# An encoder layer with routed experts on one core: the output projection made by column halves, and expert weights issued at the half

### What does this kernel compute?

```python
    branches = jnp.stack([y_dn, y_pool, y_ml], axis=2).astype(h.dtype)
    y = jnp.einsum('bsrm,rmd->bsrd', branches, w_branch)
    gate = jax.nn.sigmoid(gate_pre.reshape(nb, ns, N_BRANCH, D_MODEL))
    merged = jnp.sum(gate * y, axis=2)
    return merged @ w_out                       # 512 x 1024 by 1024 x 1024
...
        h = layer_norm(alpha * h + mix, ln_mix_g[l], ln_mix_b[l])
        ffn = moe_ffn(h, router_w, router_b, moe_w1[l], moe_w3[l], moe_w2[l])
...
    def expert_block(args):
        xblk, e = args
        act = jax.nn.silu(xblk @ w1[e]) * (xblk @ w3[e])   # w1, w3: 1024 x 512
        return act @ w2[e]                                  # w2: 512 x 1024
```

### What was edited?

The order of the eight projections becomes: column half 0 of all four tiles, then column half 1 of all four. Transposes and router products of a tile sit inside the second half's projections. The loads of the kept rows for the merge all go ahead of the second half of `w_out`, and ScalarE and VectorE split that second half after the last merge. The first half's statistics of the layer norm are taken in the first pass. Four weight rooms (2, 3, 8, 9) are issued when the fourth projection is done, and the other six (4, 5, 6, 7, 10, 11) when the eighth is. The wait for the first gathered rows now stands behind all twelve.

```diff
@@ sync engine
-                    if c not in (1, 5):
+                    if c not in (1, KT - 1):
                         continue
                     half = c // 4
                     sp.dma_start(wo[:, half, :, :], ...).then_inc(wo_in[half], 16)
...
-                for t in range(NT):
-                    if t == NT - 1:
-                        sp.wait_ge(out_done, 2 * NT - 1)
-                        first_weights(sp, (2, 3, 8))
-                        sp.wait_ge(out_done, 2 * NT)
-                        first_weights(sp, (4, 5, 6))
-                        wait(sp, S.gathered[0], 16)
-                        first_weights(sp, (7, 9, 10, 11))
-                    else:
-                        sp.wait_ge(h2_ready, t + 1)
-                        sp.dma_start(v["h2_dram"][t * P:(t + 1) * P, :], h2[:, t, :]).then_inc(h2_out, 16)
+                sp.wait_ge(out_done, NT)
+                first_weights(sp, (2, 3, 8, 9))
+                for t in range(NT - 1):
+                    sp.wait_ge(h2_ready, t + 1)
+                    sp.dma_start(v["h2_dram"][t * P:(t + 1) * P, :], h2[:, t, :]).then_inc(h2_out, 16)
+                sp.wait_ge(out_done, 2 * NT)
+                first_weights(sp, (4, 5, 6, 7, 10, 11))
+                wait(sp, S.gathered[0], 16)
@@ TensorE
-                    n = 2 * t + half
+                    n = NT * half + t
+                    if t == 0:
+                        pe.wait_ge(wo_low, 4 * half + 4)
                     if n < 2:
-                        pe.wait_ge(wo_low, 4 * half + 4)
                         pe.wait_ge(part_done, KT - 1 + n)
...
                 for t in range(NT):
                     project(t, 0)
+                for t in range(NT):
+                    project(t, 1, range(4))
                     if t >= 1:
                         turn(t - 1)
                     if t == 2:
                         pe.wait_ge(router_set, 1)
                     if t >= 2:
                         logits(t - 2)
-                    if t < NT - 1:
-                        project(t, 1)
-                    else:
-                        project(t, 1, range(4))
+                    project(t, 1, range(4, 6))
+                    if t == NT - 1:
                         logits(t - 1)
-                        project(t, 1, range(4, KT))
+                    project(t, 1, range(6, KT))
@@ ScalarE
                 for c in range(KT):
                     act.wait_ge(merged_sum, c + 1)
                     act.activation(merged_hi[:, c, :], merged[:, c, :], ACT.Copy).then_inc(merged_high, 1)
...
+                    if c < 4:
+                        weight_high(c)
+                for c in range(4, KT):
+                    weight_high(c)
@@ VectorE
                     if c >= 1:
                         merged_rest(c - 1)
+                    if 1 <= c <= 4:
                         weight_rest(c - 1)
                 merged_rest(KT - 1)
-                weight_rest(KT - 1)
+                for c in range(4, KT):
+                    weight_rest(c)
...
+                def half_stats(t, half):
+                    dve.wait_ge(res_done, NT * half + t + 1)
+                    chain.add(dve.bn_stats(stats[:, t, half, :], h2[:, t, 512 * half:512 * half + 512]))
+
                 for t in range(NT):
                     dve.wait_ge(h_in[t], 16)
                     residual(t, 0)
+                    half_stats(t, 0)
+                for t in range(NT):
                     if t == NT - 1:
                         for before in range(t):
                             router_logits(before)
                     residual(t, 1)
-                    dve.wait_ge(res_done, 2 * t + 2)
-                    for half in range(2):
-                        chain.add(dve.bn_stats(stats[:, t, half, :], h2[:, t, 512 * half:512 * half + 512]))
+                    half_stats(t, 1)
```

More of the change, by code:

```diff
@@ L2129, in turn @@
                 def turn(t):
-                    pe.wait_ge(res_done, 2 * t + 2)
+                    pe.wait_ge(res_done, NT + t + 1)
                     for half in range(2):
@@ L2222, in _, with weight_high @@
             def _(act):
+                def weight_high(c):
+                    ks = slice(2 * (c % 4), 2 * (c % 4) + 2)
+                    if c % 4 == 0:
+                        act.wait_ge(wo_in[c // 4], 16)
+                    act.activation(wo_part[0][:, c // 4, ks, :], wo[:, c // 4, ks, :], ACT.Copy).then_inc(wo_high, 1)
                 for c in range(KT):
```

### Where does the old version spend its time?

How to read it: one execution, slowest core, us unless ns; L and a number is a source line. 1 busy time by engine, 2 the same in 40 slices (tenths; PEclk the granted TensorE clock), 3 DMA queues, 4 the chain that set the end, 5 groups by cost and what they waited for, 6 DMA issues and landing times.

```text
span 1275.1 us, 14911 instructions
## 1 busy us (share of the span) xinstructions
PE 1126.6 (88%) x5666; PEld 820.0 (64%) x5666; DVE 784.2 (61%) x1001; ACT 599.1 (47%) x783; POOL 227.1 (18%) x178
## 2 busy tenths in 40 slices
PE   5999998989999999999899499998888888888864
PEld 4788866767878788877468366665555555555532
DVE  6687753664453543534473687976666666666666
ACT  7353445664414324213230376675555555666633
POOL 1000170013321313220000101112222222222100
PEclk9999999999999999999999599999999999999997
DMA  7323421053122212301662699999999999999971
GB/s 252 100 66 100 165 67 42 25 188 110 55 70 67 59 42 67 83 17 59 237 241 82 271 401 403 404 405 404 406 406 406 407 408 403 405 404 411 409 317 68
DMA packets 98174, 284.71 MB, mean 223 GB/s; under 512 B 8904, under 2 KB 58696, under 8 KB 72880
## 3 DMA queue, kind: packets, MB, share of 16 engines
q1 hardware_dynamic: 92992, 274.94, 57.0%
q0 software_dynamic: 4960, 8.22, 2.0%
q10 hardware_dynamic: 144, 0.52, 0.1%
HBM read 269.13 MB, written 22.56 MB: 229 GB/s over the span
## 4 chain that ended last, share of the span: by engine, by line
PE 36%; DMA 30%; DVE 6%; ACT 2%; issue 2%; SPq 2%; POOLq 0%; DVEq 0%; ACTq 0%
DMA wraw<-in_moe_w 27%; PE fill_ps L1251 10%; PE yb L1890 4%; PE fill_ps L1260 3%; PE hb L2124 2%; PE lv L1309 2%; PE lv L1317 2%; PE hb L1862 2%; PE hb L1863 2%; SPq L1800 1%; DMA wraw<-y_dram 1%; PE yb L2124 1%; DMA wraw<-kept_dram 1%; PE lv L1324 1%; DVE wo_lo L2293 1%
## 5 line engine op out<-in xcount | busy, mean ns | idle before, releaser
L1983 DVE TENSOR_TENSOR wlo<-wraw,whi 128x2048 fp32r<-128x2048 f32 x127 | 287.2, 2286 | 129.2 <-ACT whi L1925 129.1
L1925 ACT ACTIVATE whi<-wraw 128x2048 fp32r<-128x2048 f32 x128 | 241.2, 1909 | 151.2 <-DMA wraw<-in_moe_w 136.2
L1862 PE MATMUL hb<-whi,xs 128*128 128x512 f32 x512 | 214.0, 418 | 33.5 <-DVE wlo L1983 31.8
L1863 PE MATMUL hb<-wlo,xs 128*128 128x512 f32 x512 | 202.8, 396 | 0.0
L1251 PE MATMUL fill_ps<-h_part,gws 128*128 128x512 f32 x576 | 158.6, 416 | 1.8 <-DVE gws L1473 1.8
L1890 PE MATMUL yb<-wraw,act_t 128*64 128x512 f32 x512 | 128.8, 631 | 31.4 <-DMA wraw<-in_moe_w 25.3
L1862 PEld LDWEIGHTS hb<-whi,xs 128*128 128x128 f32 x512 | 97.4, 190 | 90.8 <-DVE wlo L1983 48.7
L370 PE MATMUL pj<-h_part,wsplit 128*128 128x512 f32 x528 | 126.0, 397 | 0.0
L1251 PEld LDWEIGHTS fill_ps<-h_part,gws 128*128 128x128 f32 x576 | 104.7, 191 | 27.1 <-issue 5.5
L370 PEld LDWEIGHTS pj<-h_part,wsplit 128*128 128x128 f32 x528 | 98.9, 188 | 24.5 <-issue 3.4
L1863 PEld LDWEIGHTS hb<-wlo,xs 128*128 128x128 f32 x512 | 97.4, 190 | 17.5
(11 more groups left out here) (416 smaller groups left out, 1758.5 us busy)
## 6 DMA issues: line engine op xcount, KB each, us to landing
wraw<-in_moe_w SPq DMA_DIRECT2D x192, 1024.0 KB, 27.4
h<-in_w_in SPq DMA_DIRECT2D x24, 512.0 KB, 4.7
kTok<-in_w_in SPq DMA_DIRECT2D x6, 1024.0 KB, 5.6
vTok<-in_w_in SPq DMA_DIRECT2D x6, 1024.0 KB, 5.7
h<-in_w_in SPq DMA_DIRECT2D x4, 1024.0 KB, 5.5
h<-in_w_branch SPq DMA_DIRECT2D x16, 256.0 KB, 2.9
y_dram<-state SPq DMA_DIRECT2D x8, 512.0 KB, 6.7
kept_dram<-h SPq DMA_DIRECT2D x16, 256.0 KB, 2.1
```

What stands on the lines that cost most here:

```text
L1862: pe.matmul(bank[:, :], lhs, whi[:, u % NSPLIT, cols], start=(half == 0 and kk == 0), stop=False)
L1863: last = pe.matmul(bank[:, :], lhs, wlo[:, u % NSPLIT, cols], start=False, stop=(half == 1 and kk == 3))
L1925: act.activation(whi[:, u % NSPLIT, :], raw[:, room, :], ACT.Copy).then_inc(S.hi_done.sem, 1)
L1983: dve.tensor_tensor(wlo[:, u % NSPLIT, :], raw[:, room, :], whi[:, u % NSPLIT, :].bitcast(F32), ALU.subtract).then_inc(S.lo_done.sem, 1)
```

### How fast was the old version?

| what | value |
|---|---|
| median of three executions | 1281.48 us (1280.74 to 1281.82) |
| the profiled execution: its time, its span | 1276.94 us, 1275.1 us |
| TensorE, busy share of the span | 88% |
| VectorE, ScalarE, busy share | 61%, 47% |
| DMA, mean over the span | 223 GB/s |
| share of the chain that ended last: TensorE, DMA | 36%, 30% |
| of it, loads of expert weights into `wraw` | 27% |
| mean granted TensorE clock | 0.972 of full |

### What was predicted before the run?

The prediction took the stream of expert weights to bound the kernel and summed -10.8 - 0.8 + 2 + 0.5 = -9.1 us to 1272.4 us, range 1268 to 1279; faster by over 0.2% had 0.87.

### Did it help?

New time over old: 0.996, so close to no change.

The changed kernel takes 1273.49 us (median of 17 executions) against 1279.25 us for the kernel before (17, taken beside it). The ratio of the runs is 0.996 with a 95% interval of 0.9948 to 0.9973: by it 5.1 us less, 3.5 to 6.7. (The two medians as they stand lie 5.8 us apart; the text goes by the ratio.)

A forecast was written before the change was run, and what follows sets the result against it.

The forecast's parts named there:

- What bounds the kernel: The stream of expert weights sets the end: DMA full from 733 us, 2.7 us per unit of 1 MB.
- What moves: Four units (7, 9, 10, 11) go from behind the first gather into idle DMA ahead of it: 10.8 us less.
- What the rooms take back: Units behind the first twelve wait now and then for rooms freed at TensorE's pace: 2 us given back.
- The merge and projection: The projection keeps its work; the earlier merge returns at most TensorE's stall of 0.78 us: 0.8 us less.
- The last store and the gather: The last tile's store shares the queues with six units and may hold the following gather: 0.5 us given back.
- The half clock: TensorE keeps its half clock of 716 to 733 us about one expert longer: 13 us more, about 1285 us; slower 0.04.

### Why was the prediction right in its direction, and nearly twice the measured gain?

The main cause of the measured outcome: the change gives the stream of expert weights a lead of four units of 1 MB, worth 10.8 us, and the stream can't keep it, because a room is filled again only when the experts have used it. In the first experts TensorE's pace decides when. In three stretches of 16 us, from 8 us behind the first gather's landing on, the DMA ran at 298, 379 and 370 GB/s, where at the same distance it had been full at 399, 403 and 405. From the gather to the end of the stream 4.4 us were gained and 6.4 us lost. With TensorE relieved of one of its products in the first eight experts, the changed kernel took 1268.24 us, 10.5 us less than the kernel before, while the same relief gave the kernel before nothing (ratio 0.9997). Against the kernel before with the same relief, the stream then gained 9.2 us of the 10.8, not 4.4; the last 1.6 us were not traced to a cause.

The forecast was 1272.4 us, 9.1 us below the 1281.48 us that the kernel before had taken in its first three executions. The measured 1273.49 us lies only 1.1 us from it, and that is luck in part: taken beside the changed kernel, the kernel before had a median of 1279.25 us, and the gain was 5.1 us and not 9.1.

Step by step:

- **What bounds the kernel.** It was said that the weight stream sets the end, at 2.7 us for a unit of 1 MB. That held. With the change the chain waits for weights from 845.93 us on, and the DMA moves 405 GB/s there.
- **What moves.** Four units were to go from behind the gather into an idle DMA, 10.8 us. They did go: all twelve rooms were issued by 708.6 us, 21 us ahead of the gather's landing, where before the last four were issued behind it. The DMA moved 165 instead of 79 GB/s from 669 to 701 us.
- **What the rooms take back: the term that was mis-sized.** 2 us were put down for waits for rooms, with both paces compared as means, 15.5 us of TensorE against 16.2 us of DMA per expert. It took 6.4 us. Nearly equal paces do not keep a lead, and a mean over five experts hides the first one. The twelve rooms hold two experts' weights, and with all of them full before the first expert begins, every further unit needs a room that an expert has just left. A stream that starts four units further on can then only follow the experts, at their pace and with the delay of the issue, until they wait for it. Behind the gather the first five rooms that came free did so one in 3.7 us, where a unit takes 2.7 us to load. In the kernel before they came free just as far from the gather, but four units that were still to be loaded filled the gaps, and the DMA was full all the time.
- **The merge and projection.** At most 0.8 us were expected, taken as TensorE's only stall; there was a second one of 0.16 us right behind it, at 654.68 us, and neither is the whole loss. With the new order and the old issue of weights the kernel took 2.7 us less than before (ratio 0.9979, 0.9966 to 0.9992). The term was sized by TensorE's idle time alone, while the chain in front of it ran through VectorE, which held back the last block of the first projection. VectorE made each chunk's rest of the merge and then its share of the low part of `w_out`, for every chunk. The kernel before, its chain:

```profile
649.82 0.61 DVE sig L2299
650.46 0.69 DVE wraw L2301
651.15 0.60 DVE merged_lo L2288
651.75 1.14 DVE wo_lo L2293
652.89 0.60 DVE merged_lo L2288
653.49 1.14 DVE wo_lo L2293
654.68 5.86 PE hb L2124 x24
```

  After the change TensorE runs without a wait from the first projection to the last. The first one begins 31.1 us instead of 31.6 us from the last kept rows' store (652.21 - 621.15 and 647.46 - 615.88), the first two together take 11.4 us instead of 13.1 (up to 663.65 and 660.54), and the last one ends 84.1 us instead of 86.3 us from that store. Which of the reordered pieces gives how much was not separated.
- **The last store and the gather.** 0.5 us were set for the last tile's store sharing the DMA with six units. That was too little: the first gather landed 729.64 - 721.94 = 7.7 us after its row numbers were ready, against 724.94 - 719.02 = 5.9 us before, 1.8 us more. Of the 2.6 us that the order alone brings up to the gather (106.5 us from the kept rows' store instead of 109.1), 2.0 were so given back.
- **The half clock.** The way to slower was a clock that stays at its lower level, 1.2 GHz, for one more expert. It is granted at 0.50 from 716 to 733 us in both kernels, with TensorE busy for less than half of that time. In the 8 us behind the gather's landing it was 0.50 in both, and in the four stretches of 16 us after that 0.99, 0.87, 0.92 and 0.93 in both. So it rose from 1.2 GHz at the same place of the work, and the change lost nothing by it.

The sum of the trace: -2.2 (projection) - 0.2 (routing) + 1.8 (store and gather) - 4.4 (stream) = -5.0 us, beside -5.1 us by the times. The forecast had 9.1 us, most of it the stream's 8.8 (10.8 less the 2 for the rooms). The misses on the projection (1.4 us too little) and on the gather (1.3 us too little given back) nearly cancel, which is luck; what is left of the error is the stream's.

### What carries over to other kernels?

A load that is issued earlier gives at most the lead that the buffers can keep: ask at which pace buffers come free just behind the point where all are full, and compare it with the stream there, not over the whole stage. Here the consumer was hardly faster than the stream in the mean and slower at its start, and more than half of the lead was lost. And when idle DMA time is filled with large transfers, look which small ones stand on the chain in it: here the store grew from 2.6 to 6.96 us. When two traces are compared, count from an event that both have: the same clock times lay 4.7 us apart in the work here, and made an equal clock look lower (0.84 against 0.99 from 733 to 749 us).

### What did the runs show of the hardware that was not expected?

Small transfers beside 1 MB weight loads took two to nearly three times as long here, although they are issued by another engine. The last tile's store of 512 KB, issued by ScalarE, took 2.6 us with the DMA nearly idle, 4.2 us beside the end of a run of loads, and 6.96 us with six units issued 13 us earlier by SyncE still under way. The first gather of 64 rows (256 KB) took 3.4 to 4.8 us in five of the six traces and 8.8 us when three units had been issued 1 to 2 us ahead of it. Holding three units back for the store alone thus moved the wait to the gather: 1275.89 us against 1273.49 us with the change alone.

The Trainium skill, "DMA: Bandwidth & Descriptors", section "Queues, rings and completion order", says that each DMA engine takes turns, packet by packet, between the queue rows that it has work for. The trace agrees in so far as the loads, the store and the gather went through three queues (q1, q10 and q0) and still slowed each other. The factors, 6.96 / 2.6 = 2.7 for the store and 8.8 / 4.3 = 2.0 for the gather (4.3 us with only the order changed), are from the runs here; that the turns between packets make these factors was not shown.
